# A hybrid recurrent layer on one core: five edits to what runs between the dense units

### What is the reference?

```python
xn = rmsnorm(x, norm_mix_g)
gq, gk, gv, gg, ga, mu, mi, mf, mo, rx, ry, gates = split(xn @ w_in + b_in)
# GLA: chunked, with decays exp(cumsum(log_sigmoid(ga @ a2) / 16))
o_gla = head_rmsnorm(gla_chunked(q, k, v, lg, S0)) * silu(gg)
# mLSTM: conv of mu, silu, block-diagonal q, k, v; chunked with a running max
hm, C, n, m = mlstm_chunked(mq, mk, mv, mi, log_sigmoid(mf), C0, n0, m0)
o_m = head_rmsnorm(hm, g) * sigmoid(mo)
# RG-LRU
xc = causal_dwconv(rx)
r_g, i_g = sigmoid(blockdiag(xc, w_r) + b_r), sigmoid(blockdiag(xc, w_i) + b_i)
log_a = 8 * r_g * log_sigmoid(lam);  a = exp(log_a)
bx = sqrt(-expm1(2 * log_a)) * (i_g * xc)
h_t = a_t * h_{t-1} + bx_t;          o_r = h * gelu(ry)
mix = g0 * (o_gla @ wb0) + g1 * (o_m @ wb1) + g2 * (o_r @ wb2)   # g = sigmoid(gates)
x = x + mix @ w_out
x = x + (gelu(conv(xn2 @ w_up_a)) * conv(xn2 @ w_up_b)) @ w_down  # xn2 = rmsnorm(x)
y = rmsnorm(x)
```

### Which lines change?

It edits five things. The start: TensorE gets 4 and 6 further identity matmuls, the last token tile's scaling moves from VectorE to ScalarE, and unit 0 loads 68 of 128 weight columns. The GLA preparation moves from unit 8 to unit 5, waits for the q and k projections alone, and the sample columns are copied apart, at unit 9; the row work moves from 5 to 6. The RG-LRU step takes its decay from an exponential on ScalarE, in place of a quotient on VectorE. The mLSTM output of the prompt is gated in `mfp` during the sample steps, and `mfin` keeps the sample columns; `cts` and `kwb` move to where `ogh` was. The RG-LRU steps are begun at unit 22 in place of 24, and the matrix memory's convolution and all its steps two units sooner.

```diff
-        plan(5, 0, ("rows", 0))
-        plan(7, 0, ("rowst", 0))
-        plan(8, 0, ("gprep", 0))
-        plan(9, 0, ("rowt", 0))
+        plan(5, 0, ("gprep", 0))
+        plan(6, 0, ("rows", 0))
+        plan(8, 0, ("rowst", 0))
+        plan(9, 0, ("rowt", 0), ("smp", 0))
...
         plan(24, 0, ("gfin", 0))
-        for i in range(3):
-            plan(24 + 2 * i, 0, ("rg", i), ("rgd", i))
-        plan(27, 0, ("cs", 0), ("cs", 1))
-        plan(29, 0, ("mconv", 0))
-        plan(30, 1, ("rg", 3))
-        plan(30, 0, ("rgd", 3))
-        plan(31, 0, ("msilu", 0), ("msilu", 1), ("mconv", 1), ("mconv", 2), ("mconv", 3))
-        plan(32, 1, ("rh", 0), ("msilu", 2), ("msilu", 3), ("mprep", 0))
-        plan(32, 0, ("mqk", 0))
-        plan(33, 1, ("mqk", 1), ("mqk", 2))
-        plan(33, 0, ("mqk", 3))
-        slots = [(u, p) for u in range(34, U_GB + 2 * KD) for p in (1, 0)]
+        for i in range(4):
+            plan(22 + 2 * i, 0, ("rg", i), ("rgd", i))
+        plan(25, 0, ("cs", 0), ("cs", 1))
+        plan(27, 0, ("mconv", 0))
+        plan(29, 1, ("msilu", 0), ("mconv", 1))
+        plan(29, 0, ("msilu", 1), ("mconv", 2), ("mconv", 3))
+        plan(30, 1, ("rh", 0), ("msilu", 2), ("msilu", 3), ("mprep", 0))
+        plan(30, 0, ("mqk", 0))
+        plan(31, 1, ("mqk", 1), ("mqk", 2))
+        plan(31, 0, ("mqk", 3))
+        slots = [(u, p) for u in range(32, U_GB + 2 * KD) for p in (1, 0)]
...
+        for h in range(H):
+            seq[3 * NMC + 1 + h].append(("mfp", h))
...
-                    sp.wait_ge(s("om"), H)
+                    sp.wait_ge(s("om"), 1)
+                    sp.wait_ge(s("ch_out"), 64)
...
+                        warm(4, 1)
                     pe.wait_ge(s("diag"), t + 1)
                     for j in range(4):
+                        if (j, t) == (3, 4):
+                            warm(6)
                         ins = normalised(j, t)
...
-                            ins = mm(halves(0)[:, r, :], w[:, 0, k, :], x[:, k, r * HT:(r + 1) * HT],
+                            ins = mm(halves(0)[0:68, r, :], w[:, 0, k, 0:68], x[:, k, r * HT:(r + 1) * HT],
...
-                            lambda: None, ready="om")
+                            lambda: pe.wait_ge(s("om"), 1))
...
             hi(0)
+            scaled(4)
...
-                act.wait_ge(s("c4"), 1)
-                then(func(rt[2][:, 0:CONVM], rt[2][:, 0:CONVM], ACT.Tanh, scale=c4[:, i:i + 1]))
-                func(rt[4][:, 0:CONVM], rt[2][:, 0:CONVM], ACT.Sqrt).then_inc(s("rg_u"), 1)
+                act.wait_ge(s("c4"), 2)
+                func(rt[4][:, 0:CONVM], rt[2][:, 0:CONVM], ACT.Tanh, scale=c4[:, i:i + 1]).then_inc(s("rg_t"), 1)
+                act.wait_ge(s("rg_t"), 2 * i + 1)
+                func(rt[2][:, 0:CONVM], rt[2][:, 0:CONVM], ACT.Exp, scale=c8[:, i:i + 1]).then_inc(s("rg_t"), 1)
+                func(rt[4][:, 0:CONVM], rt[4][:, 0:CONVM], ACT.Sqrt).then_inc(s("rg_u"), 1)
...
-                dve.wait_ge(s("evac"), U_MU)
+                dve.wait_ge(s("evac"), U_QKV + 4)
...
+                dve.wait_ge(s("rg_copied"), i + 1)
+                v.tensor_tensor(h, h, xc, ALU.mult)
+                dve.wait_ge(s("rg_t"), 2 * i + 2)
                 dve.wait_ge(s("rg_u"), i + 1)
+                then(v.scalar_tensor_tensor(out=b, in0=a, scalar=1.0, in1=b, op0=ALU.add, op1=ALU.mult))
+                then(v.tensor_tensor(b, b, h, ALU.mult))
                 if i:
                     dve.wait_ge(s("or"), i)
-                then(v.tensor_scalar(r, a, 1.0, None, ALU.add))
-                then(v.reciprocal(r, r))
-                then(v.scalar_tensor_tensor(out=a, in0=a, scalar=1.0, in1=r, op0=ALU.subtract, op1=ALU.mult, reverse0=True))
-                v.tensor_tensor(h, h, xc, ALU.mult)
-                then(v.scalar_tensor_tensor(out=b, in0=b, scalar=2.0, in1=r, op0=ALU.mult, op1=ALU.mult))
-                then(v.tensor_tensor(b, b, h, ALU.mult))
...
+            def v_mfp(h):
+                if h == 0:
+                    dve.wait_ge(s("evac"), U_GB)
+                    dve.wait_ge(s("m3_copied"), NMC)
+                q = slice(0, SEQ)
+                then(gated(h, q))
+                then(v.tensor_copy(omh[:, h, q], mq[:, h, q]))
+                v.tensor_tensor(oml[:, h, q], mq[:, h, q], omh[:, h, q].bitcast(F32), ALU.subtract)
```

More of the change, by code:

```diff
@@ L57 @@
 XN_PAIR = (0, 1, 2, 3, 1, 2, 3, 1)
-WARM = 18
 KT_IN, KT_GB, KT_DOWN, KT_MAX = 8, 12, 11, 12
@@ L151, in layer @@
         gsm = at("gsm", [P, 2, P], o + 6 * TB + 3072)
+        og0 = o
         ogh = at("ogh", [P, H, T], o, F32R)
@@ L184, in layer @@
         rt = [at(f"rt{i}", [P, PADM], w0 + 12288 + (i + 4) % 6 * 2304) for i in range(6)]
-        cts = at("cts", [P, NB, P + 1], w0)
-        kwb = at("kwb", [TS, NB, P], w0 + 4128)
+        cts = at("cts", [P, NB, P + 1], og0)
+        kwb = at("kwb", [TS, NB, P], og0 + 4128)
         m0_ = w0 + 12 * TB
@@ L231, in layer @@
         m0s = sml[0:4, 196:204]
+        c8 = sml[:, 204:208]
         praw = at("praw", [P, 3, P], w0 + 23040)
@@ L595, in start, with warm @@
             def start():
+                def warm(n, b=7):
+                    for _ in range(n):
+                        mm(bank(b)[:, 256:384], ident[:], ident[:], start=True, stop=True)
                 pe.wait_ge(s("ident"), 1)
-                for _ in range(WARM):
-                    mm(bank(7)[:, 256:384], ident[:], ident[:], start=True, stop=True)
+                warm(18)
                 def normalised(j, t):
@@ L614, in start @@
                             ins.then_inc(s("xn_mm"), 1)
-                pe.wait_ge(s("scaled0"), 2)
-                pe.wait_ge(s("scaled1"), 3)
+                pe.wait_ge(s("scaled0"), 3)
+                pe.wait_ge(s("scaled1"), 2)
                 def turned(j):
@@ L901, in nothing @@
                 pass
-            parts = {"a2": v_a2, "csn": nothing, "decays": nothing, "rgc": nothing, "mconv": nothing, "rgd": nothing, "rows": nothing, "rowst": nothing, "rowt": v_rows, "gprep": nothing, "gA": v_gA, "gB": v_gB, "gd": v_gd, "gfin": nothing,
+            parts = {"a2": v_a2, "csn": nothing, "decays": nothing, "rgc": nothing, "mconv": nothing, "rgd": nothing, "rows": nothing, "rowst": nothing, "smp": nothing, "rowt": v_rows, "gprep": nothing, "gA": v_gA, "gB": v_gB, "gd": v_gd, "gfin": nothing,
                      "cs": v_cs, "rg": v_rg, "rh": v_rh, "gelu": nothing, "mprep": nothing, "msilu": nothing, "mqk": v_mqk, "mA": v_mA, "mB": v_mB,
-                     "mC": v_mC, "m3": v_m3, "sH": v_sH, "sI": v_sI, "sN": nothing, "mout": v_mout, "mfin": nothing}
+                     "mC": v_mC, "m3": v_m3, "sH": v_sH, "sI": v_sI, "sN": nothing, "mfp": nothing, "mout": v_mout, "mfin": nothing}
             def visit(u, part):
@@ L1092, in _, with scaled @@
             root(1)
-            for t in range(2):
+            def scaled(t):
+                n = P if t < 4 else TS
                 act.wait_ge(s("diag"), t + 1)
-                half = xtok[:, t, D_MODEL // 2:D_MODEL]
-                func(half, half, ACT.Copy, scale=mstat[:, 5 + t:6 + t]).then_inc(s("scaled0"), 1)
+                half = xtok[0:n, t, D_MODEL // 2:D_MODEL]
+                func(half, half, ACT.Copy, scale=mstat[0:n, 5 + t:6 + t]).then_inc(s("scaled0"), 1)
+            scaled(0)
+            scaled(1)
             square(2)
@@ L1181, in v_rows @@
                 func(ecol[0:TS, 4, :], cols[0:TS, 4, 32:100], ACT.Exp).then_inc(s("ecol"), 1)
+                act.wait_ge(s("out"), outs[0])
+                for h in range(H):
+                    act.dma_start(ss[64 * (h % 2):64 * (h % 2) + 64, h // 2], io["state_gla_S"][0].rearrange("b h k v -> h k b v")[h])\
+                       .then_inc(s("ss_in"), 16)
             def v_rowst(_):
@@ L1188, in v_gprep @@
             def v_gprep(_):
[L1189 to L1192, removed]
                 act.wait_ge(s("db"), 1)
@@ L1365, in nothing @@
                 pass
-            parts = {"a2": v_a2, "csn": nothing, "decays": v_decays, "rgc": nothing, "mconv": nothing, "rgd": nothing, "rows": nothing, "rowst": v_rowst, "rowt": v_rows, "gprep": v_gprep, "gA": v_gA, "gB": v_gB, "gd": nothing, "gfin": v_gfin,
+            parts = {"a2": v_a2, "csn": nothing, "decays": v_decays, "rgc": nothing, "mconv": nothing, "rgd": nothing, "rows": nothing, "rowst": v_rowst, "smp": nothing, "rowt": v_rows, "gprep": v_gprep, "gA": v_gA, "gB": v_gB, "gd": nothing, "gfin": v_gfin,
                      "cs": v_cs, "rg": v_rg, "rh": v_rh, "gelu": v_gelu, "mprep": v_mprep, "msilu": v_msilu, "mqk": v_mqk, "mA": v_mA, "mB": v_mB,
-                     "mC": nothing, "m3": v_m3, "sH": v_sH, "sI": v_sI, "sN": nothing, "mout": v_mout, "mfin": v_mfin}
+                     "mC": nothing, "m3": v_m3, "sH": v_sH, "sI": v_sI, "sN": nothing, "mfp": nothing, "mout": v_mout, "mfin": v_mfin}
             def visit(u, part):
@@ L1561, in _ @@
             for t in range(2, 5):
-                n = P if t < 4 else TS
```

(24 more changed lines are left out.)

### What did one profiled run look like?

The page is one execution under the profiler, slowest core; times in us unless marked ns, Lnnn a source line. Parts: engine busy times, 40 slices in busy tenths (PEclk is TensorE's granted clock), DMA queues, the critical chain, the costliest instruction groups (busy, mean ns, idle before and its releaser), DMA issues.

```text
span 1017.5 us, 19211 instructions
## 1 busy us (share of the span) xinstructions
PE 981.0 (96%) x7548; PEld 954.0 (94%) x7548; DVE 588.2 (58%) x902; ACT 401.6 (39%) x579; POOL 259.4 (25%) x145
## 2 busy tenths in 40 slices
PE   7999999998889999998999999999999999999995
PEld 7999999897789999897999999999999999999995
DVE  5484334269973555667545678776777777423132
ACT  5643333456453555222332344444444444222121
POOL 2443222232222231331433230010000100233330
PEclk8999999999999999999999999999999999999998
DMA  5236223243122222523422532233222323432212
GB/s 145 63 101 138 82 64 80 57 123 95 43 66 71 63 62 64 144 73 94 149 82 62 93 88 83 82 93 92 82 82 87 98 83 98 116 93 86 85 57 88
DMA packets 171816, 89.31 MB, mean 88 GB/s; under 512 B 13594, under 2 KB 169888, under 8 KB 171767
## 3 DMA queue, kind: packets, MB, share of 16 engines
q1 hardware_dynamic: 154341, 79.16, 28.1%
q10 hardware_dynamic: 17426, 9.47, 3.5%
HBM read 82.29 MB, written 6.32 MB: 87 GB/s over the span
## 4 chain that ended last, share of the span: by engine, by line
PE 84%; DVE 9%; issue 3%; ACT 1%; POOL 1%; DMA 0%; ACTq 0%; DVEq 0%; POOLq 0%
PE ps L581 74%; PE ps L570 2%; DVE rt L1828 1%; PE ps L804 1%; POOL wlo L505 1%; PE ps L885 1%; PE ps L889 1%; DVE mq L1957 1%; PE ps L634 1%; PE ps L823 1%; DVE rt L1829 1%; DMA xtok<-x_prompt 0%; DVE rt L1531 0%; PE ps L819 0%; DVE gv L1802 0%
## 5 line engine op out<-in xcount | busy, mean ns | idle before, releaser
L505 POOL TENSOR_TENSOR wlo<-stage,whi 128x1024 fp32r<-128x1024 f32 (+2 forms) x77 | 229.9, 2986 | 499.4 <-ACT whi L1060 382.1
L581 PE MATMUL ps<-xh,whi 128*128 128x272 f32 x1536 | 323.5, 292 | 3.7 <-ACT sg L1385 2.5
L581 PE MATMUL ps<-xh,wlo 128*128 128x272 f32 x1536 | 318.1, 289 | 0.0
L581 PE MATMUL ps<-xl,whi 128*128 128x272 f32 x1536 | 317.5, 288 | 0.0
L581 PEld LDWEIGHTS ps<-xh,whi 128*128 128x128 f32 x1536 | 243.1, 189 | 7.8 <-issue 4.4
L581 PEld LDWEIGHTS ps<-xl,whi 128*128 128x128 f32 x1536 | 242.2, 189 | 0.0
L581 PEld LDWEIGHTS ps<-xh,wlo 128*128 128x128 f32 x1536 | 240.5, 189 | 0.0
L1060 ACT ACTIVATE whi<-stage 128x1024 fp32r<-128x1024 f32 (+2 forms) x59 | 72.6, 1230 | 166.5 <-PE ps L581 161.2
L1069 ACT ACTIVATE whi<-stage 128x1024 fp32r<-128x1024 f32 (+1 forms) x54 | 59.9, 1110 | 145.9 <-PE ps L581 141.3
L554 POOL COPY up<-fst 128x16 f32 (+1 forms) x44 | 23.6, 538 | 231.3 <-DVE ca L2061 228.4
L2061 DVE SCALAR_TENSOR_TENSOR ca<-up,par,ca 128x560 f32<-128x560 f32 x88 | 70.3, 799 | 6.1 <-DVE ca L2061 3.2
(11 more groups left out here) (413 smaller groups left out, 1354.0 us busy)
## 6 DMA issues: line engine op xcount, KB each, us to landing
stage<-w_in SPq DMA_DIRECT2D x52, 512.0 KB, 3.9
stage<-w_up SPq DMA_DIRECT2D x44, 512.0 KB, 3.7
stage<-w_down SPq DMA_DIRECT2D x16, 704.0 KB, 4.6
stage<-w_branch SPq DMA_DIRECT2D x24, 256.0 KB, 4.2
stage<-w_out SPq DMA_DIRECT2D x8, 512.0 KB, 4.0
ch<-state_mlstm_C ACTq DMA_DIRECT2D x4, 512.0 KB, 4.1
s_mlstm_C<-ch ACTq DMA_DIRECT2D x4, 512.0 KB, 3.2
xp<-x_prompt SPq DMA_DIRECT2D x1, 2048.0 KB, 7.7
```

Of the source, the lines that this page charges most:

```text
L505: pool.tensor_tensor(wlo[:, slot, 0:kt], stage[:, slot, 0:kt], whi[:, slot, 0:kt].bitcast(F32), ALU.subtract).then_inc(s("lo"), 1)
L581: ins = mm(dst[:, r, :], w[:, slot, k0 + k, :], x(k)[:, r * HT:(r + 1) * HT], start=first and k == 0 and q == 0, stop=last and k == n - 1 ...
```

### What were the times without the change?

| | before |
|---|---|
| time, median of 3 | 1016.35 us |
| profiled execution: its time, its span | 1019.24 us, 1017.5 us |
| TensorE matmul busy | 981.0 us (96%) |
| VectorE busy | 588.2 us (58%) |
| ScalarE busy | 401.6 us (39%) |
| GpSimd busy | 259.4 us (25%) |
| mean granted TensorE clock | 0.982 |
| DMA, mean | 88 GB/s |

### What did the forecast say?

TensorE was taken as the bound, working 981 of 1017.5 us. Terms 2.5 + 1.8 + 9 + 5.5 = 18.8 us, less about 1 us for small new waits, gave 1016.4 - 18 = 998.5 us, range 992 to 1006 us.

### Faster or slower?

Faster: a run takes 1.1% less time than it did.

| | before | after |
|---|---|---|
| time, median | 1016.41 us (1015.52 to 1017.73, 4 runs) | 1005.69 us (1003.15 to 1007.89, 4 runs) |
| ratio to before | 1 | 0.9893, 95% interval 0.9866 to 0.9919 |
| profiled execution: its time, its span | 1019.24 us, 1017.5 us | 1005.02 us, 1003.3 us |
| TensorE busy, idle | 981.0 us, 36.5 us | 975.9 us, 27.4 us |

The kernel is 10.7 us faster, a little over half of the 18 us that were forecast. The two traces differ by 14.2 us: the execution of before that was profiled took 2.8 us more than its median and that of after 0.7 us less.

A forecast was written before the change was run, and what follows sets the result against it.

The forecast's parts named there:

- The bound: Whole kernel: TensorE bounds it, working 981 of 1017.5 us, so only its idle pockets and slow stretches can be won.
- The start: From 14 to 27 us: filler matmuls and a scaling moved to ScalarE win 2.5 us of the 5.5 us lost.
- The GLA preparation: Done sooner, it frees VectorE for the row copies, so TensorE's 1.8 us wait for ecol should go.
- The recurrent block: Between 217 and 313 us: 9 of 16 us of pockets and clock come back, as reciprocals leave VectorE.
- the price of the move: Four blocks and two matrix-memory convolutions now precede the first gated product, so VectorE reaches it some 5 us sooner, not 20.
- The last branch: Before the last branch: early gating of half the matrix memory's output and its last step two units sooner win 5.5 of 6.3 us.
- The strongest way to the other side: Ahead of the first gated product TensorE waits over 15 us, at half clock; other terms halved, about 1020 us; slower 0.04.

### Why the sum was too large and the sign right

**The outcome.** The forecast was 18 us; the change made the kernel 10.7 us faster (1016.4 to 1005.7 us), and its main cause is the RG-LRU formula, which takes the decay from an exponential on ScalarE: with the quotient on VectorE put back alone the kernel took 1015.5 us, 0.9986 of before. What the formula gives on the kernel before by itself was not run. The start's edits gave the next part: alone, they took the kernel before to 0.9950, 4 to 5 us. Against them stands the move of the recurrent block's and the matrix memory's steps by two units: without it the four other edits gave 1000.7 us.

The gated product that is spoken of below is VectorE's multiplication of a branch unit's gate and branch products; TensorE's following products wait for it, and the first one, that of unit 29, is where VectorE had fallen behind.

**The bound.** The forecast took TensorE as the bound and looked only for its idle pockets and slow stretches. That held in the runs: the times moved with TensorE's idle time and clock in a stretch, and not with VectorE's busy time as such, which was 577.7 us without the move, 3.9 us more than in the changed kernel, while the time was 4.8 us shorter by the ratio.

**The start.** The forecast was 2.5 us of the 5.5 us lost there, said to be half to two thirds of it, though half is already 2.75 us. The runs gave more: with the start's edits alone unit 0 ended 3.6 us sooner and from unit 4 on all ran 4.4 us sooner, since TensorE had no gap and a granted clock of 1.00 from 14 to 27 us, where it had idled 2.1 us at 0.74, and a wait for weights of 0.5 us vanished.

**The GLA preparation.** The forecast was 1.8 us, the whole of TensorE's wait for ecol, the exponentials that ScalarE makes from the rows, with the preparation moved from unit 8 to unit 5. That step failed: the wait left, but the row transposes at unit 9 now waited 1.2 us for VectorE, which does the row work after the preparation, and a stretch at half clock followed (a clock of 0.54 from 86.7 to 90.4 us). With the preparation put back alone the kernel took 1005.4 us, so this edit was worth nothing. The forecast had looked at what left the wait, not at what now stood behind the moved work.

**The recurrent block.** The forecast was 9 us back from 16 us of pockets and slow clock (12.8 us idle and some 3.8 us of clock). This is the term that was mis-sized, and it accounts for most of the shortfall: over the 96 us from 217 to 313 us TensorE's idle time fell only from 12.8 to 10.2 us, at a clock of 0.96 both times. It had said that VectorE would reach the first gated product some 5 us sooner; it came at 267.1 us, where it had been at 266.6, 4 us later against the units around it. Two things were missing. The first is the price of the move: it sets the fourth RG-LRU step and two convolutions ahead of that product, which the forecast named but set at too little. The first step, now in VectorE's 17.1 us of idleness ahead of the GLA output, did not fit there: VectorE began on that output at 213.8 us, and at 207.5 us with the steps at their old units. In that run the product came at 255.8 us, TensorE idled 5.9 us in the stretch, and the kernel took 1000.7 us. The second is GpSimd: its operations on the weights' low halves, 2.4 to 3.7 us each, hold VectorE up, and the forecast had no term for it. Summing what VectorE's operations took over their usual time, from the block's start to that product, gives 8.4 us before (2.9 us for 0.75, 1.2 for 0.75, 3.3 for 0.16, 3.3 for 0.75), 17.6 us after, and 13.5 us with the steps at their old units: a part of the move's price is that more operations came to lie beside GpSimd's. With the low halves of nine units left out, the product came at 253.8 us, TensorE idled 2.1 us in the stretch, and the time was 993.8 us. The sign of it, operations of 2.9 and 3.3 us of a kind that takes 0.75 us, stood in the trace of before.

The scan and the products that lost time in the block, with two inputs (a scan of 1.34 us took 4.57), and the copies of 8 columns (3.29 us for 0.16) ended with a GpSimd operation or up to 1.2 us behind it. Not every VectorE operation lost time beside one: in the kernel before a reciprocal, with a single input, took its 3.70 us from 219.61 us on, beside a GpSimd operation from 219.82 to 222.22 us, and that one took 2.40 us, as it does elsewhere (2.38 and 2.39 us); and a copy of a matmul's result (`vt<-ps`, 0.69 us, as in its other instances) ran from 339.98 us on, beside a GpSimd operation from 338.57 to 342.05 us. What decides which operation waits was not shown.

**The last branch.** The forecast was 5.5 us of the 6.3 us lost before unit 45, by gating the prompt part of the mLSTM output early and by the move. In the traces the 43 us from 440 to 483 us went from 4.3 us idle at 0.91 to 2.2 us idle at 1.00, some 6 us, which looks about right. But 3.9 us of it is clock, and with the start's edits alone the clock was 1.00 there as well, so only the idle time can be laid to the edits for this branch. Which edit did it is partly open: with the output gated whole, but two units sooner, no wait for it was left either, and the time was 1008.5 us (0.9919, against 0.9893 for the changed kernel, intervals overlapping); the whole piece then held TensorE up for 1.9 us elsewhere. With the split and without the move the wait was gone too. So the split is enough for the wait, and the move, whose cost came out above, was not needed for it.

**The strongest way to the other side.** It was that VectorE falls so far behind ahead of the first gated product that TensorE idles over 15 us there. In the changed kernel it did not (10.2 us idle in the whole stretch, clock 0.96); with the quotient back it came near (16.3 us idle in the stretch, clock 0.91), and all of the gain was gone.

### What carries over to other kernels?

A step is best moved ahead only as far as it fits into idle time of its own engine: what does not fit comes in front of the next thing that the busy engine waits for, and delays it (here the first gated product came 11.2 us later than without the move, although VectorE had idled 17.1 us ahead of the GLA output). Before small VectorE operations are counted by their durations, compare the same line's shortest and longest instance (here 0.16 and 3.3 us of one copy), and lay the long ones beside GpSimd's timeline. A wait that is taken away by reordering should be followed to whatever now stands in the moved work's old place (here 1.8 us for ecol went, and 1.2 us for the rows came).

### What did the runs show of the hardware?

A copy of 8 columns on VectorE took 3.29 us beside GpSimd's operation on low halves, and 0.16 us with those left out: the profile counted the time in which it was held up as VectorE's busy time, so the engine looked busy and not idle. Two GpSimd operations in a row (240.1 to 247.1 us) stretched two VectorE operations in a row, from 1.5 to 7.9 us together. Taking 9 such operations away gave 11.3 us, although in the changed kernel's trace TensorE waited for no low half.

With the start's edits, ten identity matmuls more among them, the granted clock from 14 to 27 us was 1.00 in each profiled execution (0.74 before); the matmuls were not tried by themselves. Stretches of about 3.5 us at half clock came and went between profiled executions of nearly the same program, as the one at 86.7 to 90.4 us did (a clock of 0.54 in the changed kernel, 1.00 with the low halves of nine units left out). Single executions of the kernel before spread from 1011.9 to 1020.3 us, and their mean granted clocks go with that, 0.989 for the shortest and 0.980 for the longest.
